# The feed-forward gate's products taken 512 columns wide, with three seams of a two-block transformer kernel rearranged

## What was changed

In `feed_forward`, the gate's 24 products of 256 columns per step become 8 of 512 columns (high weights over the high and the low columns at once, into one whole PSUM bank) and 8 of 256 (low weights over the high columns, into the bank's first half). ScalarE copies the second half out, VectorE adds the first half to it, and silu then reads that sum from SBUF. At the six seams where a product is scaled and added to x, ScalarE squares the product's first tile already at the end of the block before, as soon as TensorE has finished that tile, VectorE starts with tile 0, and the mean is put between VectorE's two scalings so that the root runs beside the second. The square root's table load moves ahead. Layer 0's four memory transposes join the twelve of the retention in one block, whose scratch for squares shrinks from twelve to four tiles. In the mLSTM's block the last three low parts go from GpSimd to VectorE, and the 16 small multiplications by head at its end become four wider ones on VectorE and 16 scalings on ScalarE.

```diff
@@ -297,27 +297,36 @@
     return (K.sig(n) for n in ("squared", "mean_done", "root_done", "summed", "scaled", "turned", "high_made", "low_made"))
 
 
-def square_product(K, act, junk, sums):
-
-
-    halfway, squared = K.sig("half_squared"), K.sig("squared")
-    act.activation(junk[:, 0, :], product(K, 0), ACT.Square, accum_out=sums[:, 0:1]).then_inc(halfway.sem, 1)
-    act.wait_ge(*K.sig("half_scaled").at(1))
-    act.activation(junk[:, 1, :], product(K, 1), ACT.Square, accum_out=sums[:, 1:2]).then_inc(squared.sem, 1)
-
-
-def scale_product(K, dve, y, row):
-
-    halfway, order = K.sig("half_scaled"), K.orders["dve"]
-    dve.tensor_tensor(y[:, 1, :], product(K, 1), K.rows[:, row % 2, :], ALU.mult).then_inc(halfway.sem, 1)
-    dve.wait_ge(*K.sig("half_squared").at(1))
-    order(dve, dve.tensor_tensor(y[:, 0, :], product(K, 0), K.rows[:, row % 2, :], ALU.mult))
+def square_tile(K, act, junk, t):
+
+    return act.activation(junk, product(K, t), ACT.Square, accum_out=K.stat[:, t:t + 1])
+
+
+def square_first(K, act, junk):
+
+    act.wait_ge(*K.sig("pair_scored").at(1))
+    square_tile(K, act, junk, 0)
+
+
+def scale_and_root(K, dve, y, row, weight):
+
+
+
+    ss, order = K.stat[:, 0:MT], K.orders["dve"]
+    squared, mean_done, root_done = (K.sig(n) for n in ("squared", "mean_done", "root_done"))
+    dve.tensor_tensor(y[:, 0, :], product(K, 0), K.rows[:, row % 2, :], ALU.mult)
+    dve.wait_ge(*squared.at(1))
+    dve.tensor_scalar(ss, ss, weight ** -2 / D, weight ** -2 * EPS, ALU.mult, ALU.add).then_inc(mean_done.sem, 1)
+    scaled = order.mark(dve.tensor_tensor(y[:, 1, :], product(K, 1), K.rows[:, row % 2, :], ALU.mult))
+    dve.wait_ge(*root_done.at(1))
+    order(dve, dve.reciprocal(ss, ss))
+    order.after(dve, scaled)
 
 
 def entry_scalar(K, act, E):
     squared, mean_done, root_done, summed, scaled, turned, high_made, low_made = entry_signals(K)
     if E.weight is not None:
-        square_product(K, act, E.xs, E.sums[0])
+        square_tile(K, act, E.xs[:, 1, :], 1).then_inc(squared.sem, 1)
         rstd(K, None, act, E.sums[0], D, squared, mean_done, root_done)
     for t in range(MT):
         if E.weight is not None:
@@ -335,8 +344,7 @@
     order = K.orders["dve"]
     if E.weight is not None:
         dve.wait_ge(*K.row_loaded(E.row))
-        scale_product(K, dve, E.y, E.row)
-        rstd(K, dve, None, E.sums[0], D, squared, mean_done, root_done, 1, E.weight)
+        scale_and_root(K, dve, E.y, E.row, E.weight)
         for t in range(MT):
             dve.scalar_tensor_tensor(E.src[:, t, :], E.y[:, t, :], E.sums[0][:, t:t + 1], E.src[:, t, :],
...
@@ -1249,6 +1256,8 @@
                             used(K, last)
                         elif follow is not None and c % 2 and k == KD - 1:
                             last.then_inc(made.sem, 1)
+                        elif row is not None and (c, t, k) == (3, 0, KD - 1):
+                            last.then_inc(K.sig("pair_scored").sem, 1)
             if follow is not None and tiles == MT:
                 keep_awake(K, pe, 7, 40)
 
@@ -1270,6 +1279,10 @@
         def _(act):
             for c in range(4):
                 split_hi(K, act, n0 + 2 * c + 2)
+                if row is not None and c == 0:
+                    act.activation(K.stat[:, 59:60], K.stat[:, 59:60], ACT.Sqrt)
+                if row is not None and c == 3:
+                    square_first(K, act, K.mix[:, 0, :])
                 if follow is not None and c == 3:
                     follow.scalar_half(act, 1)
                 split_hi(K, act, n0 + 2 * c + 3)
@@ -1278,6 +1291,8 @@
     K.taken += 4
     if follow is not None:
         made.past(2 * (tiles - 1)), follow.past()
+    if row is not None:
+        K.sig("pair_scored").past(1)
 
 
 class GatedAhead:
@@ -1452,6 +1467,8 @@
 
     with ExitStack() as local:
         act_out = K.sbuf("silu", [P, 2, SEQ], ctx=local)
+        gate = K.sbuf("gate_whole", [P, 2, SEQ], ctx=local)
+        gated, halved = K.sig("gated"), K.sig("pair_raised")
         whole = K.sbuf("hid_whole", [P, 2, SEQ], ctx=local)
         hid = K.sbuf("hid", [P, 2, 2, SEQ], FP32R, ctx=local)
 
@@ -1465,6 +1482,11 @@
                 for k in range(KD):
                     if entry is not None and m == 0:
                         entry_column(K, pe, entry, k)
+                    if m == 0:
+                        both = K.ps[:, 4 + 2 * (f % 2), :]
+                        pe.matmul(both, weight[0][:, k, :], columns[:, :, k, :], start=(k == 0), stop=False)
+                        last = pe.matmul(both[:, 0:SEQ], weight[1][:, k, :], columns[:, 0, k, :], start=False, stop=(k == KD - 1))
+                        continue
                     last = product3(pe, K.ps[:, 4 + 2 * (f % 2) + m, 0:SEQ], [w[:, k, :] for w in weight],
...
@@ -1478,6 +1500,8 @@
                 for h in range(2):
                     last = product3(pe, K.ps[:, 2 * t + h, :], [hid[:, f % 2, m, t * P:(t + 1) * P] for m in range(2)],
                                     [w[:, h * BANK:(h + 1) * BANK] for w in weight], f == 0, f == FT - 1)
+                if isinstance(f, int) and (f, t) == (FT - 1, 0):
+                    last.then_inc(K.sig("pair_scored").sem, 1)
             used(K, last)
 
         def steps(engine, step):
@@ -1537,7 +1561,9 @@
                     act.wait_ge(unit_used, n0 + up_unit(f) + 1 + i * BODY_UNITS)
                     if f >= 2:
                         act.wait_ge(hidden.sem, hidden.base + STEPS * (f - 1) + i * (STEPS * TILES_BODY))
-                    act.activation(act_out[:, f % 2, :], K.ps[:, 4 + 2 * (f % 2), 0:SEQ], ACT.Silu).then_inc(silued.sem, 1)
+                    act.activation(act_out[:, f % 2, :], K.ps[:, 4 + 2 * (f % 2), SEQ:2 * SEQ], ACT.Copy).then_inc(halved.sem, 1)
+                    act.wait_ge(gated.sem, gated.base + f + 1 + i * TILES_BODY)
+                    act.activation(act_out[:, f % 2, :], gate[:, f % 2, :], ACT.Silu).then_inc(silued.sem, 1)
                     if ahead is not None and isinstance(i, int):
                         ahead.scalar_step(act, f)
                     if f < FT - 1:
@@ -1546,9 +1572,9 @@
                     if opening is not None and isinstance(i, int):
                         opening.scalar_step(act, f, entry)
                 steps(act, step)
+                act.activation(K.stat[:, 59:60], K.stat[:, 59:60], ACT.Sqrt)
                 split_ahead(K, act, split_hi, K.taken + FFN_SLOTS)
-
-                act.activation(K.stat[:, 59:60], K.stat[:, 59:60], ACT.Sqrt)
+                square_first(K, act, entry.xs[:, 0, :])
 
             @block.vector
             def _(dve):
@@ -1560,6 +1586,9 @@
                 def step(f, i):
                     if f < FT - 1:
                         split_lo(K, dve, n0 + up_unit(f + 1), i)
+                    dve.wait_ge(halved.sem, halved.base + f + 1 + i * TILES_BODY)
+                    dve.tensor_tensor(gate[:, f % 2, :], act_out[:, f % 2, :], K.ps[:, 4 + 2 * (f % 2), 0:SEQ], ALU.add)\
+                       .then_inc(gated.sem, 1)
 
                     dve.wait_ge(unit_used, n0 + up_unit(f) + 2 + i * BODY_UNITS)
                     dve.wait_ge(silued.sem, silued.base + f + 1 + i * TILES_BODY)
@@ -1580,7 +1609,7 @@
...
@@ -2011,7 +2040,7 @@
     return units
 
 
-def retention(K, rows, decay, mix):
+def retention(K, rows, decay, mix, others):
 
 
     order = K.orders["dve"]
@@ -2022,7 +2051,7 @@
         q = K.sbuf("ret_q", [P, HEADS, SEQ], ctx=local)
         k = K.sbuf("ret_k", [P, HEADS, SEQ], ctx=local)
         transposes(K, [([x4[:, t, h, :] for t in range(MT)], dst[:, h, :].rearrange("p (t n) -> p t n", n=P), factor)
-                       for x4, dst, factor in ((q4, q, None), (k4, k, DV ** -0.5)) for h in range(HEADS)])
+                       for x4, dst, factor in ((q4, q, None), (k4, k, DV ** -0.5)) for h in range(HEADS)] + others)
 
         y = K.sbuf("ret_y", [P, MT, HEADS, DV], ctx=local)
         lag = K.sbuf("lag", [P, 2, MT, SEQ], ctx=local)
@@ -2030,7 +2059,7 @@
         keep = K.sbuf("keep", [P, 2, MT * SEQ], ctx=local)
         scores = K.sbuf("scores", [P, 2, MT * SEQ], ctx=local)
         row = K.sbuf("row", [P, TOK], ctx=local)
-        junk = K.sbuf("junk", [P, MT * HEADS, DV], ctx=local)
+        junk = K.sbuf("junk", [P, 2 * MT, DV], ctx=local)
         gate = rows[:, :, 3 * TOK:4 * TOK]
         less, spread = (K.stat[:, at:at + MT * HEADS].rearrange("p (h t) -> p h t", t=MT) for at in (0, 32))
         ready, weighed, exped, out_ready, taken, raised = (K.sig(n) for n in (
@@ -2124,8 +2153,10 @@
             def _(act):
                 def square(h):
                     act.wait_ge(*centred.at(h + 1))
+                    if h >= 2:
+                        act.wait_ge(*squared.at(h - 1))
                     for t in range(MT):
-                        last = act.activation(junk[:, MT * h + t, :], y[:, t, h, :], ACT.Square, bias=less[:, h, t:t + 1],
```

(54 more changed lines are left out.)

## The computation

```python
D_MODEL = 1024; SEQ = 256; D_FF = 2816; FFN_RES_WEIGHT = 0.5

def rms_norm(x, g):
    xf = x.astype(jnp.float32)
    y = xf * lax.rsqrt(jnp.mean(xf * xf, axis=-1, keepdims=True) + NORM_EPS)
    return (y * g.astype(jnp.float32)).astype(x.dtype)

def swiglu(h, w_gu, w_down):
    g, u = jnp.split(h @ w_gu, 2, axis=-1)
    return (jax.nn.silu(g) * u) @ w_down

def first_block(...):
    ...
    for l in range(DEPTH):                       # two layers
        ng = norm_gains[l]
        x = x + FFN_RES_WEIGHT * rms_norm(swiglu(rms_norm(x, ng[0]), ffn_w_gu[l, 0], ffn_w_down[l, 0]), ng[1])
        h = rms_norm(x, ng[2])
        ...                                      # layer 0: retention; layer 1: latent attention
        mem_out = memory_attention(qm, mem_n, mem_w_kv[l])
        mix = jnp.concatenate([tok, mem_out], axis=-1) @ w_o[l]
        x = x + rms_norm(mix, ng[3])
        x = x + FFN_RES_WEIGHT * rms_norm(swiglu(rms_norm(x, ng[4]), ffn_w_gu[l, 1], ffn_w_down[l, 1]), ng[5])
    return x

def _mlstm_out(h, o, g, dtype):                  # second block, first mixer
    y = _headnorm(h.transpose(0, 2, 1, 3), g)
    return (y * jax.nn.sigmoid(o.astype(jnp.float32))).astype(dtype)
```

## Baseline

| | |
|---|---|
| median of 3 runs | 4272.39 us (4271.37 to 4272.67) |
| the profiled execution | 4271.56 us, span 4269.5 us |
| TensorE (PE) busy | 4071.9 us, 95% of the span |
| VectorE (DVE), ScalarE (ACT), GpSimd (POOL) busy | 68%, 50%, 10% |
| granted TensorE clock | 0.979 mean; 1.00 from 22 to 203 us, the first feed-forward layer |
| squaring one product tile at a seam (ACT L304) | 1.02 us, 0.19 us more to read the sum |
| scaling one product tile at a seam (DVE L312, L314) | 1.22 us, one every 1.14 us |
| mean, root, reciprocal at a seam (L269, L274, L271) | 0.17, 0.20, 0.17 us; 0.3 us idle between them |
| first seam: DVE L312 starts, DVE L271 ends | 205.60 us, 208.69 us |
| memory transposes' block: first PE L990, first PE L1925 after it | 354.07 us, 356.79 us |
| mLSTM's block, last rows: last ACT L2666 starts, DVE L2631 (16 of them, 12 shown from 1361.88 us) end | 1362.14 us, 1367.20 us |
| the same block: DVE L2623 beside a POOL L230 | 4.50 us for 128x2048 |

### Its profile

How to read it: one execution, slowest core, us unless ns; L and a number is a source line. 1 busy time by engine, 2 the same in 40 slices (tenths; PEclk the granted TensorE clock), 3 DMA queues, 4 the chain that set the end, 5 groups by cost and what they waited for, 6 DMA issues and landing times. The chain is left out here.

```text
span 4269.5 us, 71303 instructions
## 1 busy us (share of the span) xinstructions
PE 4071.9 (95%) x25486; PEld 3585.4 (84%) x25486; DVE 2922.3 (68%) x5724; ACT 2117.1 (50%) x3340; POOL 443.1 (10%) x480
## 2 busy tenths in 40 slices
PE   8997999989998889999999899999998889999998
PEld 8986999879887788888888888888887788888887
DVE  5655565555557598777777897777776598777776
ACT  4445444454434455555555555555554555555554
POOL 0000000000102064000000550000001163000000
PEclk9999999999999999999999999999999999999999
DMA  6556555555321232555555315555552223555554
GB/s 253 185 214 244 186 212 186 200 218 188 130 93 43 99 109 93 193 187 192 191 187 211 129 67 190 188 194 188 189 219 85 94 80 112 193 187 191 192 187 167
DMA packets 104425, 711.91 MB, mean 167 GB/s; under 512 B 13760, under 2 KB 14368, under 8 KB 21184
## 3 DMA queue, kind: packets, MB, share of 16 engines
q1 hardware_dynamic: 95088, 657.37, 42.9%
q0 software_dynamic: 8880, 52.12, 3.1%
q10 hardware_dynamic: 288, 0.15, 0.0%
HBM read 703.19 MB, written 6.39 MB: 166 GB/s over the span
## 5 line engine op out<-in xcount | busy, mean ns | idle before, releaser
L223 ACT ACTIVATE units<-ring 128x1024 fp32r<-128x1024 f32 x1194 | 1261.2, 1057 | 936.0 <-PE ps L260 899.5
L230 DVE TENSOR_TENSOR units<-ring,units 128x1024 fp32r<-128x1024 f32 x1116 | 1364.8, 1225 | 500.1 <-ACT units L223 472.2
L3549 PE MATMUL ps<-wide,units 128*128 128x512 f32 x2904 | 717.5, 389 | 3.0 <-PEq L3435 3.0
L3549 PEld LDWEIGHTS ps<-wide,units 128*128 128x128 f32 x2904 | 544.7, 188 | 116.7 <-issue 3.5
L258 PE MATMUL ps<-units,weighted 128*128 128x512 f32 x1536 | 603.0, 393 | 4.4 <-DVE units L230 4.4
L259 PE MATMUL ps<-units,weighted 128*128 128x512 f32 x1536 | 602.0, 392 | 0.0
L260 PE MATMUL ps<-units,weighted 128*128 128x512 f32 x1536 | 597.6, 389 | 0.0
L3599 ACT ACTIVATE low_halves<-ps 128x256 f32<-128x256 f32 x363 | 139.4, 384 | 623.4 <-PE ps L3551 623.4
L3551 PEld LDWEIGHTS ps<-wide,units 128*128 128x128 f32 x2904 | 396.2, 190 | 28.3
L3551 PE MATMUL ps<-wide,units 128*128 128x256 f32 x2904 | 404.9, 282 | 0.0
L258 PE MATMUL ps<-h_pair,units 128*128 128x256 f32 x1408 | 395.4, 281 | 1.7 <-DVE units L230 1.7
(11 more groups left out here) (531 smaller groups left out, 6774.6 us busy)
## 6 DMA issues: line engine op xcount, KB each, us to landing
ring<-in_stream SPq DMA_DIRECT2D x597, 1024.0 KB, 4.8
quad_ring<-in_mod_w POOLq DMA_DIRECT2D x12, 4096.0 KB, 14.6
front<-residuals_dram SPq DMA_DIRECT2D x5, 1024.0 KB, 7.1
gain_rows<-in_norm_gains SPq DMA_DIRECT2D x6, 512.0 KB, 4.9
peer_keys<-in_keys SPq DMA_DIRECT2D x3, 1024.0 KB, 6.4
ml_mask<-in_ml_mask SPq DMA_DIRECT2D x1, 2048.0 KB, 8.1
residuals_dram<-residual SPq DMA_DIRECT2D x2, 1024.0 KB, 9.6
front<-mod_rows_dram SPq DMA_DIRECT2D x4, 512.0 KB, 7.9
```

Source lines behind the costliest of these rows:

```text
L223: act.activation(K.parts(n)[0], K.raw(n), ACT.Copy).then_inc(K.sig("hi_made").sem, 1)
L230: dve.tensor_tensor(lo, K.raw(n), hi.bitcast(FP32), ALU.subtract).then_inc(K.sig("unit_split").sem, 1)
L3549: pe.matmul(both, hi[:, k, :], pair[:, :, k, :], start=(k == 0), stop=False)
```

## Timing with the edit

Run time stayed within half a per cent, down by 0.4%.

| | before | changed |
|---|---|---|
| median of 8 runs | 4270.16 us (4265.86 to 4274.80) | 4255.24 us (4248.72 to 4261.08) |
| ratio | | 0.996, 95% interval 0.9950 to 0.9971 |
| profiled execution, its span | 4271.56, 4269.5 us | 4248.72, 4246.6 us |
| granted TensorE clock, profiled execution | 0.979 | 0.983 |
| PE busy | 4071.9 us | 4055.4 us |

The kernel became faster by 14.9 us by the medians, 12 to 21 us by the interval.

The account below looks back on a forecast made before the run. It took TensorE to set the pace in the feed-forward layers and to wait for chains at the seams and the mLSTM's end; 7 + 2.5 + 1.7 + 3 = 14 us faster gave 4258 us, range 4252 to 4266.

Parts of the forecast that it names:

- The gate's wide products: Feed-forward layers: each of 704 replaced pairs saves 0.007 to 0.012 us, 5 to 8 us in all, taken as 7.
- the copy, the addition and the later silu fit in the step: Feed-forward step of 8.47 us: copy (about 0.4 us), addition (0.4 us) and later silu fit; hidden tile needed a step later.
- the forecast's own counter-argument: Feed-forward: late weight splits make TensorE wait 0.2 us in each of 88 steps, 18 us, giving 4276 us; slower 0.05.
- The seams: Six seams: chain from product to reciprocal falls from 3.09 to about 2.65 us, 0.4 us each, together 2.5 us.
- The memory transposes: Layer 0: their own block goes, saving 2.7 us; four more evacuations give back about 1, leaving 1.7 us.
- The mLSTM's end: End of mLSTM block, TensorE waiting 5.7 us: wider multiplications, ScalarE's share and less GpSimd beside VectorE free 3 us.

## Afterwards

### Why the prediction was right about the time, and wrong about the gate

The prediction summed four terms to 14 us: 7 from the feed-forward gate's wide products, 2.5 from the six seams, 1.7 from the memory transposes, 3 from the end of the mLSTM's block, and forecast 4258 us. The kernel went from 4270.16 to 4255.24 us, 14.9 us. The total was met because errors cancelled; the term that it called the largest was worth nothing.

**Main cause.** The time came from ends of blocks where TensorE waits for chains of work on VectorE and ScalarE, and from a higher granted clock, not from TensorE's products. With the seams' part alone the kernel was 5.2 us faster, with the mLSTM's part alone 7.7 us, with the gate's part alone 0.4 us slower (4270.20 against 4269.76 us over 12 and 29 runs), with the memory transposes alone 0.3 us faster. The whole change without the gate took 4254.29 us, as good as the change with it within the noise of six and eight runs. The four medians alone add up to 12.8 us. The traces account for the change at equal clock, 10.3 us: 4.9 us less wait at the seams, 3.6 at the mLSTM's end, 1 to 2 at the memory transposes, 0.5 in the feed-forward layers.

**The gate's wide products: 7 us forecast, none to be measured.** The step read one product of 512 columns at the experts' 0.226 us or this stage's 0.231 against two of 256 at 0.119 each, 7 to 12 ns saved for each of 704 pairs. The mechanism was right in direction: every steady step went from 8.47 to 8.43 us in the first layer and from 8.45 to 8.42 in the others. But that is 4 to 5 ns a pair, some 3 us in all. The forecast took the pace of the first layer for all four. In the other three, already in the kernel before, 24 products of 256 columns took 2.83 us and 12 of 512 took 2.80, 0.118 and 0.233 us each, so that a pair has less to give. The experts' 0.226 did not hold in this stage either; with the gate's 16 products in the experts' order, all wide ones first, the wide one came at 0.2325, so the order is not what gives the experts their 0.226. The Trainium skill, page "TensorE: Matmul & The Clock Gate", section "Back-to-back issue gap", gives N / 2.4 + 2.5 ns for an isolated product at the full clock; by it a pair would save 2.5 ns, an estimate of 1.8 us for 704 pairs. The trace agrees in that a pair saves only a few ns, but its distances, 118 to 119 and 231 to 233 ns, are longer than the 109 and 216 of that formula, and far longer for 512 columns than the about 131 ns that the same section gives for a stream with weight loads; here the measurement decides.

Part of that was given back at the edges. The step "the copy, the addition and the later silu fit in the step" holds in the steady steps and in the two middle layers, and fails in the outer two. ScalarE's copy goes without silu's table, whose load of 1.28 us used to run beside TensorE's products and now stands between copy and silu. In the last layer ScalarE also has two squares for the next stage to do behind it, and the weights split behind those come late: with the gate alone TensorE waited 0.83 us for a unit in that layer's second step, and 0.5 us in the first layer's last step. The two outer layers took 1.9 and 0.4 us longer in all. Most of the 1.9 is clock, not the gate: in that execution the granted clock was 0.95 from 16 to 50 us, after a wait of 2.1 us that had been 1.7; in the changed kernel it stayed at 1.00 after a wait of 2.0 us, and the first layer took 0.5 us longer. There the four layers together were 0.5 us shorter than before (750.2 against 750.7 us), too little to show in the medians. The outer layers' waits are the forecast's own counter-argument, late splits of weights, at single steps instead of at each of 88.

**The seams: 2.5 us forecast, 5 to 6 measured.** The chain was read right, and its end set TensorE's start. From the first scaling to the reciprocal it fell from 3.09 to 2.49 us behind the feed-forward layers, 0.6 instead of the 0.4 forecast. The forecast counted six seams; TensorE's wait for the normed tile stands at five. What the forecast left out is a table load: at the two seams behind the mixers' output projections ScalarE loaded the root's table (1.28 us) between the squares and the root, with VectorE idle 1.27 us for it. The change does that load in the projection's block, and TensorE's wait there fell from 2.25 to 0.67 us. These two seams made 3.2 of the 4.9 us by which the wait for the normed tile shrank. The loads could be counted in the old trace: three on the root's line, one left now.

**The memory transposes: 1.7 us forecast, 0.3 by the medians, 1.6 at equal clock.** With this part alone the ratio to before is 1.0000 (0.9991 to 1.0009), so the medians show no gain. By the traces the forecast's working fits: the block that goes saved the 2.7 us that were forecast, and the longer block of transposes, which was to cost 1 us, cost 0.9 against two other kernels with the old block in which the granted clock was low there as well (6.3 us from its first transpose to the next products, against 5.41). The profile of the kernel before shows 3.74 us for the old block, but at a clock of 1.00 instead of 0.68: compared with that one execution the two shifts seem to cancel. The mean clock over 11 runs was 0.9790 against 0.9794, which by the slope below is 1.2 us the other way; whether the part causes that or the runs fell so is open.

**The mLSTM's end: 3 us forecast, 3.6 at the wait and 7.7 in the time.** The mechanism was right: TensorE's wait fell from 5.7 to 2.1 us, 16 small operations of 6.38 us became four of 2.50 on VectorE and 16 on ScalarE, and a multiplication of 128x2048 beside GpSimd's work fell from 4.50 to 2.29 us once GpSimd was idle. The row of 16 hides a part of it: one of them took 2.43 us instead of 0.34, until GpSimd's last operation had ended; in all, GpSimd's three low parts held VectorE up by 2.2, 2.1 and 2.1 us, and cost it 1.2 us each once it made them itself. How the 3.6 us divide was not measured, as no run changed one without the other. The Trainium skill, page "GPSIMD Engine Reference", section "1. Specifications", says that GpSimd shares its SBUF interfaces with VectorE and contends with VectorE instructions that have two SBUF inputs. This one has two, and the trace agrees, with nearly half of its time.

**What the sum had no term for: the clock.** The mean granted clock rose from 0.9794 over 45 runs of before to 0.9815 over 8 of the changed kernel, and runs of one kernel differ by it: 0.001 goes with 2.9 us. By that slope 6 us of the change in mean time is clock and about 10 us shorter waits. Of the four parts only the mLSTM's end goes with a higher clock: with it alone the mean was 0.9808 over 11 runs, with the gate's 0.9795, the seams' 0.9796 and the memory's 0.9790. In the stretch behind it the same 1378 products took 205.9 us at 0.96 in one execution and 212.2 us at 0.92 in that of before. That a shorter idle time of TensorE at that point (2.1 us instead of 5.7) is what keeps the clock up is argued from this, not shown: no run changed that idle time alone, and single executions with the seams' part or the memory transposes alone, which keep the wait of 5.7 us, had 0.96 and 0.95 there.

### What to carry to other kernels

Look first for waits of the busiest engine at the ends of stages: a table load, a small operation repeated 16 times, or two engines in each other's way cost microseconds there, while wider products in a stream without gaps saved 4 ns each. Split a merged row before blaming its operations: 2.1 of 6.38 us belonged to one of 16. Price a wide product by the distance from start to start in every stage that it stands in, with copy and table of its first step counted. Before two traces are compared, compare their granted clocks in that very stretch: the same 24 transposes and what follows them took 3.74 us at 1.00 and 5.41 at 0.68. When several parts go in together, time each alone: here one forecast of 7 us was worth nothing and the total was right nevertheless.

### What the runs showed of the hardware

- At a granted clock of 1.00, products of 256 columns that nothing delays came every 0.119 us in the first feed-forward layer, every 0.118 in the other three, and every 0.113 in one layer of one kernel: 24 of them took 2.72 us there and 2.83 in the layers beside it, with the same code. Other stages differ too: 191 of them in the second layer's output projection came every 0.114 us in the kernel before and every 0.118 with the gate's part alone, which does not touch them. The cause was not found.
- GpSimd's low parts and VectorE's operations with two SBUF inputs held each other up until the other's had ended: VectorE's 128x2048 took 4.50 us instead of 2.29, its 128x256 2.54 instead of 0.41, its 128x128 2.43 instead of 0.34, each ending after GpSimd's; GpSimd's 128x1024 took 3.46 us instead of 2.42 when it came second.
- Runs of one kernel spread over 9 to 17 us, and most of it goes with the mean granted clock (0.978 to 0.982 over 45 runs of before).
